# Output projection of two mixed layers: the four head-norm spread matmuls moved between the chunks of the first panel

**Trace summary.** How to read it: one execution, slowest core, us unless ns; L and a number is a source line. 1 busy time by engine, 2 the same in 40 slices (tenths; PEclk the granted TensorE clock), 3 DMA queues, 4 the chain that set the end, 5 groups by cost and what they waited for, 6 DMA issues and landing times. The chain is left out here.

```text
span 4459.5 us, 45103 instructions
## 1 busy us (share of the span) xinstructions
PE 3871.2 (87%) x17816; PEld 2994.1 (67%) x17816; DVE 1556.8 (35%) x2009; ACT 1006.5 (23%) x1535; POOL 1162.5 (26%) x670
## 2 busy tenths in 40 slices
PE   6995777899999999999999968986796899867967
PEld 6773554688888888788888857763374687633746
DVE  2124666421111268531111245412245322122453
ACT  2002564210010127220110111310253112102520
POOL 3222441333333346333333322301003322010031
PEclk9996777899999999999999989975797899757978
DMA  2123330111111121211111101320411112204111
GB/s 97 52 72 104 100 101 18 48 48 51 48 47 47 61 74 44 85 47 47 47 47 48 51 29 38 104 88 30 113 29 57 53 33 82 87 30 113 29 57 57
DMA packets 76112, 269.08 MB, mean 60 GB/s; under 512 B 8752, under 2 KB 9936, under 8 KB 75984
## 3 DMA queue, kind: packets, MB, share of 16 engines
q1 hardware_dynamic: 53888, 188.15, 13.5%
q10 hardware_dynamic: 15184, 54.02, 3.3%
q0 software_dynamic: 6912, 25.17, 1.7%
HBM read 215.67 MB, written 51.64 MB: 60 GB/s over the span
## 5 line engine op out<-in xcount | busy, mean ns | idle before, releaser
L1115 POOL CAST tk_w_hi<-tk_w_raw 128x1024 fp32r<-128x1024 f32 x160 | 178.6, 1116 | 1194.9 <-PE tk_acc L191 549.9
L191 PE MATMUL tk_acc<-tk_b_hi,tk_w_hi 128*128 128x512 f32 x1280 | 397.4, 392 | 10.4 <-POOL tk_w_lo L1117 10.4
L191 PE MATMUL tk_acc<-tk_a_hi,tk_w_hi 128*128 128x512 f32 x1280 | 398.8, 393 | 3.4 <-POOL tk_w_lo L1117 2.7
L191 PE MATMUL tk_acc<-tk_b_lo,tk_w_hi 128*128 128x512 f32 x1280 | 399.2, 393 | 0.0
L191 PE MATMUL tk_acc<-tk_a_lo,tk_w_hi 128*128 128x512 f32 x1280 | 398.8, 393 | 0.0
L1117 POOL TENSOR_TENSOR tk_w_lo<-tk_w_raw,tk_w_hi 128x1024 fp32r<-128x1024 f32 x160 | 394.3, 2465 | 12.8
L191 PE MATMUL tk_acc<-tk_b_hi,tk_w_lo 128*128 128x512 f32 x1280 | 396.7, 391 | 0.0
L191 PE MATMUL tk_acc<-tk_a_hi,tk_w_lo 128*128 128x512 f32 x1280 | 396.2, 391 | 0.0
L1355 DVE TENSOR_TENSOR xT<-tk_acc,xT 128x1024 f32<-128x1024 f32 x80 | 98.0, 1225 | 617.7 <-PE tk_acc L191 617.7
L1262 ACT ACTIVATE tk_sq<-tk_r 128x1024 f32<-128x1024 f32 x64 | 68.0, 1062 | 1078.6 <-DVE tk_r L1380 1078.6
L191 PEld LDWEIGHTS tk_acc<-tk_b_hi,tk_w_hi 128*128 128x128 f32 x1280 | 240.8, 188 | 62.4 <-POOL tk_w_lo L1117 10.8
(11 more groups left out here) (371 smaller groups left out, 6568.7 us busy)
## 6 DMA issues: line engine op xcount, KB each, us to landing
tk_w_raw<-in_w_trunk SPq DMA_DIRECT2D x160, 512.0 KB, 3.5
da_w_mod<-in_ada_w POOLq DMA_DIRECT2D x48, 512.0 KB, 3.9
pj_w_raw<-in_w_in SPq DMA_DIRECT2D x44, 512.0 KB, 3.6
qk_w_raw<-in_w_qkv SPq DMA_DIRECT2D x24, 512.0 KB, 3.6
qk_dram<-qk_o ACTq DMA_DIRECT2D x16, 512.0 KB
proj_dram<-pj_o ACTq DMA_DIRECT2D x16, 512.0 KB, 2.6
mw_h_z<-proj_dram ACTq DMA_DIRECT2D x16, 512.0 KB, 9.0
mw_w_raw<-in_w_out SPq DMA_DIRECT2D x16, 512.0 KB, 3.6
```

Source lines behind the costliest of these rows:

```text
L191: last = pe.matmul(self.acc[:, u, s * HALF:(s + 1) * HALF], w[:, u, k, :], h[:, k, s * HALF:(s + 1) * HALF], start=(k == order[0] and part ...
L1115: pool.tensor_copy(pn.hi[:, u, :, :], pn.raw[:, u, :, :]).then_inc(sems[f"w_hi{u}"], 1)
```

**Starting point.**

- median of 3 runs: 4458.01 us (4457.34 to 4460.27)
- the profiled execution: 4461.27 us, span 4459.5 us
- TensorE busy / VectorE busy: 3871.2 us (87%) / 1556.8 us (35%)
- projection of the first mixed layer, from its first load to its last sum: about 3396 to 3544 us
- projection of the second, the same: from about 4283 us
- TensorE idle before the four spreads of the first, until diagonals came: 40.1 us

**Reference program.**

```python
for l in range(DEPTH):                                   # 2 layers
    ...
    r_o = rms_norm(r_o).astype(x.dtype).reshape(b, s, RET_WIDTH)        # heads of 64
    ...
    g_o = rms_norm(g_o, gla_norm[l]).astype(x.dtype).reshape(b, s, GLA_WIDTH)
    mixed = jnp.concatenate([r_o * jax.nn.silu(rz), m_o * jax.nn.silu(mz),
                             g_o * jax.nn.silu(gz)], axis=-1)
    x = x + gate[:, None, :] * (mixed @ w_out[l])
```

**Change tried.** Where a projection has chunks that are normed one by one, the loop over spreads becomes a method for one spread, `spread_norm`. The first pair of panels is taken out of the loop. In its first panel, spread 0 is issued just before the fourth chunk worked, spread 1 before the fifth, spread 2 before the sixth and spread 3 before the seventh, each ahead of that chunk's own wait. Only the two `linear_residual` stages of the mixed layers take this path.

```diff
     def products(self, pe, h_hi, h_lo):
         self.credit(pe)
-        if self.prep:
+        if self.prep.whole or not self.prep.normed:
             self.prep.tensor(pe)
-        with pe.Fori(0, self.pairs) as i:
+            begin = 0
+        else:
+            ahead = [c.k for c in self.prep.chunks][DK - 1 - len(self.prep.normed):DK - 1]
+            spreads = {k: n for n, k in enumerate(ahead)}
+
+            def first(k):
+                if k in spreads:
+                    self.prep.spread_norm(pe, spreads[k])
+                self.prep.wait_chunk(pe, k)
+
+            self.product(pe, 0, 0, h_hi, h_lo, first)
+            self.product(pe, 1, 0, h_hi, h_lo)
+            begin = 1
+        with pe.Fori(begin, self.pairs) as i:
             for u in range(2):
                 self.product(pe, u, i, h_hi, h_lo, self.before_chunk(pe))
...
+    def spread_norm(self, pe, s):
+        m, sems, c = self.m, self.sems, self.normed[s]
+        pe.wait_ge(sems["h_diag"], s + 1)
+        if s:
+            pe.wait_ge(sems["h_y"], s)
+        for g in range(c.groups):
+            rows = slice(g * P // c.groups, (g + 1) * P // c.groups)
+            slot = g if c.groups == 2 else s % 2
+            for h in range(2):
+                last = pe.matmul(self.spread[rows, h * HALF:(h + 1) * HALF], m.ones[:, rows],
+                                 self.diag[:, slot, h * HALF:(h + 1) * HALF], start=True, stop=True)
+        last.then_inc(sems["h_spread"], 1)
```

More of the change, by code:

```diff
@@ L336, in tensor @@
             last.then_inc(sems["h_sums"], 1)
[L337 to L347, removed]
+        for s in range(len(self.normed[:1] if self.whole else self.normed)):
+            self.spread_norm(pe, s)
+    def spread_norm(self, pe, s):
[10 more added lines that the diff above has]
+        last.then_inc(sems["h_spread"], 1)
     def vector(self, dve):
```

**Forecast.** A chain through VectorE and TensorE, not TensorE's work, bounds the kernel where the change acts. Slip of 13 to 18 us, less 3 to 4 back and 1 per spread: about +10 per layer, +20 for two, 4478 us, range 4467 to 4490.

**Outcome.** New time over old: 1.0048, so close to no change.

| | before | after |
|---|---|---|
| median of 6 runs | 4459.14 us (4457.34 to 4462.53) | 4480.77 us (4476.12 to 4484.38) |
| ratio, 95% interval | 1 | 1.0048 (1.0035 to 1.0061) |
| profiled execution, span | 4461.27 us, 4459.5 us | 4481.26 us, 4479.5 us |
| first projection, from the first gain to the eighth sum | 143.75 us | 154.50 us |
| second projection, the same | 143.89 us | 155.44 us |

The last two lines run from the start of VectorE's first instruction of the stage (a memset) to the start of its eighth update of `xT`, which waits for the last panel. The two projections give 10.75 + 11.55 = 22.3 us; the medians differ by 21.6 us. So the loss lies in the two stages that the change touches.

The account below looks back on a forecast made before the run.

Parts of the forecast that it names:

- the chain of norms got longer because each spread stands behind a chunk: First panel, mixed layers: TensorE runs in order, so spread s waits behind chunk 2+s; the last norm slips 13 to 18 us.
- A turn gains a low part and a chunk: Each later turn: low part (1.21 us) plus chunk, 4.0 us at half clock, 2.6 at full, three times; 1 us off per spread.
- The first norm slips by chunk plus spread: Start of the norms: spread 0 waits for the third low part, then a chunk; first norm 5 to 6.5 us later.
- The first turn gains as much as the others: Turn after the first norm: same gain as the other two, 4.0 us at half clock or 2.6 at full.
- 3 to 4 us come back from the panel behind the last norm: Behind the last norm: norm, gate, cast, low part and one chunk, about 8 us, replace 11 to 12 us of panel.
- the 10 us per layer: Net loss forecast for each mixed layer, about +10 us, +20 for two.
- 13 to 18 us of slip: Last norm of each mixed layer: delay from the later first norm and the three longer turns together.
- the extra instructions: Rival posed with an experiment: writing the first pair out, with its instructions and their loading, costs the time; near 4480 us.
- the full clock would hold and bring the kernel back to even: Condition for not slower: spreads of 1.9 us and chunks of 1.4 us at full clock, each layer even, 4458 us.

**Why the prediction was right, and which of its sizes were off.**

The forecast was 4478 us in 4467 to 4490, with 0.85 on slower by over 0.2%; measured were 4480.77 us, a ratio of 1.0048 (1.0035 to 1.0061). The two projections grew by 10.75 and 11.55 us.

- **The main cause, as forecast: the chain of norms got longer because each spread stands behind a chunk.** VectorE and TensorE hand the norms to each other, diagonals, spread, norm, one after the other. TensorE ran its matmuls in the order of issue, so a spread issued behind a chunk waits for that chunk, and the chunk for a low part that VectorE writes only after the diagonals of that same spread. A chunk here is six matmuls of the first panel, a low part the remainder that VectorE writes for them, and a turn the time from one norm to the next. The time from the third low part to the last norm grew from 30.46 to 41.45 us in the first projection and from 30.46 to 42.12 in the second. With the same spreads issued one chunk earlier, behind a chunk whose low part is older than the diagonals, it was 29.66 us, and the stage took 141.23 us instead of 154.50. With the spreads where the change puts them and the low part written before the diagonals, it was 34.93 us. The Trainium skill, page "TensorE: Matmul & The Clock Gate", opening table, says of TensorE's queue that its reordering is partial: it pulls weight loads ahead of matmuls in flight. This trace agrees, in that no matmul passed another: the second spread, whose diagonals were done at 3427.19, started at 3431.23, right behind its chunk.
- **A turn gains a low part and a chunk, 4.0 us at half clock, less 1 us for a faster spread: right.** The second turn went from 9.50 to 12.75 us: 1.14 for diagonals and low part, 2.86 for the chunk, and 0.75 back since the spread and its semaphore took 3.00 us in place of 3.75. The third gained 3.71 us. The four spreads took 1.95, 2.05, 2.94 and 3.39 us, on average 1.1 us less than the 3.69 before.
- **The first norm slips by chunk plus spread, 5 to 6.5 us: too much.** It slipped by 3.72 us: from 0.07 us before the end of the third low part, as the profile has it, to 3.65 us behind it. The chunks ahead of it ran close together, the clock granted over them was 0.80 and over the first spread 1.00, and that spread took 1.95 us instead of 3.69.
- **The first turn gains as much as the others: wrong.** It went only from 11.54 to 11.85 us. Before, its diagonals took 6.56 us, beside GpSimd's split of the second panel's weights and then its gate; with the later norm the split was over, and they took 4.50 us. The forecast counted 4.50 us for every pair. With the first spread put ahead of the panel the norm came early again, the diagonals took 6.58 us, and the first turn 14.67 us. The late first spread thus cost little in the end: without it the last norm came 0.35 us earlier after the third low part, 0.92 in the second projection, in part because a spread in the first turn was slower there, 2.79 us in place of 2.05. The Trainium skill, page "SBUF — State Buffer", section "SBUF: two separate sides", says that of a VectorE instruction with two inputs from SBUF and a GpSimd instruction that reads SBUF, whichever starts first blocks the other for its whole length. The diagonals have two such inputs, and their times here fit that (6.56 us beside two GpSimd instructions, 4.50 beside one), though no run here separates it.
- **3 to 4 us come back from the panel behind the last norm: right in kind, too much in size.** From the last norm to the first sum it was 10.26 us instead of 12.26; about 8 instead of 11 to 12 had been forecast. The last chunk was counted at full clock, 1.4 us, but from its start to the sum 3.23 us passed, at a granted clock of 0.50. And 1.48 us were lost again in the second panel, 12.67 us instead of 11.19, since the clock rose only within it (0.58 granted over its first 3.5 us, 1.00 after). The forecast took the second panel as unchanged.
- **The sum.** First projection: 3.72 for the first norm, 0.31 + 3.25 + 3.71 for the turns, -2.00 for the panel behind, 1.48 for the second panel, 0.27 ahead of it all: 10.74 us, and 10.75 were measured. The terms that were forecast too high (first norm, first turn) and the return that was forecast too high about cancelled, and so the 10 us per layer came out. How close it came is in part luck. The forecast's own terms, 13 to 18 us of slip less 3 to 4 for the panel and 1 for each of four spreads, give 5 to 11 us, with 10 near the upper end.
- **What fell.** The first pair of panels written out ahead of the loop, with the spreads still in one group, gave stages of 143.32 and 142.75 us, against 143.75 and 143.89 before: the extra instructions are not the cause. That the full clock would hold and bring the kernel back to even did not come: the chunks in the turns ran at a granted clock of 0.50. By the forecast's own prices it would not have been even either: a first norm 3.3 us later and three turns 0.8 us longer, less the 3 to 4 us back, leave about 2 us per layer.

What the whole times of the experiments are worth: the kernel with spreads one chunk earlier measured a ratio of 1.0 (0.9962 to 1.0039) to the kernel before. Its stages are 2.5 and 2.6 us shorter; that it is faster as a whole is not shown. That the cause is the chain rests on the stages of the profiled executions, two projections each.

**What to carry to other kernels.**

Before work is put into an idle stretch of an engine that runs in order, ask when that work's own inputs come: work that was ready before the awaited operand cost next to nothing here, work that became ready after it held up what stood behind it. Here one place in the issue order decided between 154.50 and 141.23 us for the stage. An engine's idle total is a poor sign of success: with the low part written before the diagonals TensorE waited 38.2 us in the first projection, less than the 40.1 us before the change, and yet the stage took 147.80 us against 143.75. What set the stage was the chain of norms, 34.93 us there and 30.46 before.

**What the runs showed of the hardware that was not expected.**

- The same eight spread instructions took 1.95, 2.05, 2.94 and 3.39 us in one projection, at granted clocks of 1.00, 0.93, 0.66 and 0.56; before the change they took 3.69 us in the same projection (3.67 in one of four). The first stood behind three chunks that ran close together (6.07 us busy of 8.20). The other three all stood behind 6.94 or 6.95 us of idle time and one chunk of 2.9 us at 0.50, so what ran directly ahead does not tell them apart; why the clock rose earlier over one than over the next is not shown.
- Before the change the full clock came after a spread had ended, while TensorE ran nothing, and was gone at the next spread. Over the end of the second spread of the first projection, the pause behind it, and the start of the third (length, busy time with instructions, granted clock, DMA share, GB/s):

```profile
3428.60:3430.40 1.80, 1.74 (x6) 0.56 0.00 0
3430.40:3432.40 2.00, 0.00 (x0) 1.00 0.00 0
...
3436.20:3438.20 2.00, 2.00 (x6) 0.50 0.00 0
```

- The same two diagonals took 4.50 us beside one GpSimd instruction and 6.56 us beside two. In the slower pair the first ended 1.08 us after GpSimd's split, the second 1.08 us after its gate, and the fastest single diagonal of that trace took 1.22 us: most of each seems to have run only once the GpSimd instruction was over. A later start of the VectorE step therefore gave 2.06 us back by itself.
